# Attention probabilities normalised on VectorE instead of ScalarE, in a two-layer hybrid encoder step

**Trace summary.** How to read it: one execution, slowest core, us unless ns; L and a number is a source line. 1 busy time by engine, 2 the same in 40 slices (tenths; PEclk the granted TensorE clock), 3 DMA queues, 4 the chain that set the end, 5 groups by cost and what they waited for, 6 DMA issues and landing times.

```text
span 2540.2 us, 62352 instructions
## 1 busy us (share of the span) xinstructions
PE 2469.0 (97%) x24614; PEld 2342.0 (92%) x24614; DVE 1184.7 (47%) x2168; ACT 630.2 (25%) x1235; POOL 1342.0 (53%) x1780
## 2 busy tenths in 40 slices
PE   8998999999999999999999989999999999999998
PEld 7997888899979999999999978888999899999998
DVE  5357884644465322121443678736444753121224
ACT  4122344322242211011230233443221422010112
POOL 7634443521157766666775444434222577666665
PEclk9999999999999999999999999999999999999999
DMA  5212122301154222222242222232112532222221
GB/s 208 94 40 91 64 70 94 116 29 42 42 174 152 83 84 83 83 83 83 83 149 75 64 83 67 70 112 80 42 42 81 169 126 79 84 84 83 85 83 68
DMA packets 67687, 223.75 MB, mean 88 GB/s; under 512 B 8736, under 2 KB 9632, under 8 KB 66432
## 3 DMA queue, kind: packets, MB, share of 16 engines
q1 hardware_dynamic: 44496, 159.08, 18.5%
q10 hardware_dynamic: 22960, 61.34, 7.1%
HBM read 190.25 MB, written 29.03 MB: 86 GB/s over the span
## 4 chain that ended last, share of the span: by engine, by line
PE 88%; DVE 4%; DVEq 2%; issue 2%; ACT 2%; ACTq 1%; DMA 1%; POOL 0%; SPq 0%
PE dense L566 73%; PE mix L566 14%; DVEq L1751 2%; ACT region_b L1170 1%; PE mix L1000 1%; DVE region_b L2051 1%; POOL w_lo L553 0%; DVE region_b L2171 0%; DMA region_b<-region_b 0%; DVE x L2069 0%; ACT x L1170 0%; DVE region_b L2083 0%; PE dense L1000 0%; ACTq L1192 0%; ACTq L1243 0%
## 5 line engine op out<-in xcount | busy, mean ns | idle before, releaser
L549 POOL TENSOR_SCALAR w_hi<-w_raw 128x512 fp32r<-128x512 f32 x592 | 378.3, 657 | 1152.9 <-PE dense L566 905.4
L553 POOL TENSOR_TENSOR w_lo<-w_raw,w_hi 128x256 fp32r<-128x256 f32 x1184 | 963.6, 844 | 24.7
L566 PE MATMUL dense<-in_hi,w_hi 128*128 128x288 f32 x2432 | 679.9, 294 | 10.4 <-DVE in_lo L1860 5.1
L566 PE MATMUL dense<-act_hi,w_hi 128*128 128x288 f32 x2272 | 674.4, 307 | 15.7 <-POOL w_lo L553 12.3
L566 PE MATMUL dense<-in_lo,w_hi 128*128 128x288 f32 x2432 | 678.4, 294 | 0.0
L566 PE MATMUL dense<-act_lo,w_hi 128*128 128x288 f32 x2272 | 649.5, 297 | 0.0
L566 PE MATMUL dense<-act_hi,w_lo 128*128 128x288 f32 x2272 | 536.4, 297 | 0.0
L566 PE MATMUL dense<-in_hi,w_lo 128*128 128x288 f32 x2432 | 522.5, 296 | 0.0
L566 PEld LDWEIGHTS dense<-in_hi,w_hi 128*128 128x128 f32 x2432 | 458.0, 188 | 13.0 <-DVE in_lo L1860 6.3
L566 PEld LDWEIGHTS dense<-act_hi,w_hi 128*128 128x128 f32 x2272 | 432.7, 190 | 32.4 <-DVE act_lo L1769 11.3
L566 PEld LDWEIGHTS dense<-in_lo,w_hi 128*128 128x128 f32 x2432 | 458.5, 189 | 0.0
(11 more groups left out here) (199 smaller groups left out, 2469.1 us busy)
## 6 DMA issues: line engine op xcount, KB each, us to landing
w_raw<-in_stream SPq DMA_DIRECT2D x296, 512.0 KB, 3.3
region_b<-gate_scratch ACTq DMA_DIRECT2D x48, 288.0 KB, 3.1
gate_scratch<-region_b ACTq DMA_DIRECT2D x36, 288.0 KB, 2.3
x_scratch<-x ACTq DMA_DIRECT2D x2, 2304.0 KB, 14.6
y_scratch<-y_mix ACTq DMA_DIRECT2D x2, 2304.0 KB, 7.6
y_mix<-y_scratch ACTq DMA_DIRECT2D x2, 2304.0 KB, 10.2
x<-x_scratch ACTq DMA_DIRECT2D x2, 2304.0 KB, 9.0
gate_scratch<-region_a ACTq DMA_DIRECT2D x12, 288.0 KB, 2.1
```

Of the source, the lines that this page charges most:

```text
L549: hi = nc.gpsimd.tensor_scalar(w_hi[:, v, c], w_raw[:, s, c], 1.0, 1.0, ALU.mult, ALU.mult)
L553: lo = nc.gpsimd.tensor_tensor(w_lo[:, v, c], w_raw[:, s, c], w_hi[:, v, c].bitcast(F32), ALU.subtract)
L566: return nc.tensor.matmul(out, lhsT, rhs, start=start, stop=stop, skip_group_check=True)
```

**Timings so far.**

| quantity | before |
|---|---|
| median of 3 runs | 2545.41 us (2542.25 to 2546.09) |
| profiled execution, own time / span | 2542.25 us / 2540.2 us |
| TensorE matmul busy | 2469.0 us (97%) |
| VectorE busy | 1184.7 us (47%) |
| ScalarE busy | 630.2 us (25%) |
| GpSimd busy | 1342.0 us (53%) |
| chain that ended last, by engine | TensorE 88%, VectorE 4%, its queue 2%, ScalarE 2% |

**Task.**

```python
def dsa_block(q, qi, wi, k_all, v_all, ki_all, limit, topk):
    dots = jnp.einsum('bqhd,bsd->bqhs', qi.astype(F32), ki_all.astype(F32))
    score = jnp.einsum('bqhs,bqh->bqs', jax.nn.relu(dots), wi.astype(F32)) * INDEX_SCALE
    ...
    _, idx = lax.top_k(score, topk)
    ...
    logits = jnp.einsum('bqcgd,bqncd->bqcgn', qg, k_sel.astype(F32)) * (SA_HEAD_DIM ** -0.5)
    logits = jnp.where(valid[:, :, None, None, :], logits, -jnp.inf)
    p = jax.nn.softmax(logits, axis=-1)
    o = jnp.einsum('bqcgn,bqncd->bqcgd', p, v_sel.astype(F32))
```

**Patch.** The reciprocal of the row sums is followed on VectorE by a drain and a multiply of the probabilities in place, which signals TensorE. ScalarE's scaled copy, its place in ScalarE's program and the semaphore between the two engines are gone.

```diff
@@ semaphores
-        at_scores, at_logits, at_exp, at_sums, at_probs = ...
+        at_scores, at_logits, at_exp, at_probs = ...
@@ ScalarE
-                def probs(run):
-
-                    b, half = run // 8, run % 2
-                    n, keys = (P, (b + 1) * P) if b < 4 else (C, T)
-                    act.wait_ge(at_sums, l * 40 + (run + 1))
-                    op(prob[0:n, half, 0:keys], prob[0:n, half, 0:keys], ACT.Copy,
-                       scale=stat[0:n, half, 3:4]).then_inc(at_probs, 1)
-
                 exps(0, 1)
-                probs(0)
-                probs(1)
...
                         for r in (run + 2, run + 3):
                             exps(r // 8, r % 8)
-                        for r in (run + 2, run + 3):
-                            probs(r)
...
                     if run > 32:
                         out_head(run - 1)
-                    if 31 < run < 39:
-                        probs(run + 1)
...
                         out_head(31)
                         exps(4, 0)
-                        probs(32)
@@ VectorE, normalised(run)
                     dve.wait_ge(at_exp, l * 40 + (run + 1))
-                    v.reciprocal(stat[0:n, half, 3:4], stat[0:n, half, 2:3]).then_inc(at_sums, 1)
+                    v.reciprocal(stat[0:n, half, 3:4], stat[0:n, half, 2:3])
+                    settle()
+                    v.tensor_scalar(prob[0:n, half, 0:keys], prob[0:n, half, 0:keys], stat[0:n, half, 3:4], None,
+                                    ALU.mult).then_inc(at_probs, 1)
```

More of the change, by code:

```diff
@@ L436, in build @@
         ix_pe, ix_act, ix_dve = sem("ix_pe"), sem("ix_act"), sem("ix_dve")
-        at_scores, at_logits, at_exp, at_sums, at_probs = sem("at_scores"), sem("at_logits"), sem("at_exp"), sem("at_sums"), sem("at_probs")
+        at_scores, at_logits, at_exp, at_probs = sem("at_scores"), sem("at_logits"), sem("at_exp"), sem("at_probs")
         at_turned, at_values = sem("at_turned"), sem("at_values")
```

**Forecast.** TensorE, busy for 97% of the span, was taken to bound the kernel. About -2.5 us for the shorter hop, some +9 us on VectorE less about 2, and +2 us for slower matmuls gave about +6.5 us: 2552 us, range 2544 to 2563.

**After the run.** Slower: a run takes 0.74% more time than it did.

| quantity | before | after |
|---|---|---|
| median of 5 runs | 2545.41 us (2540.20 to 2546.09) | 2562.93 us (2557.35 to 2566.88) |
| ratio, 95% interval | | 1.0074 (1.0057 to 1.0090) |
| profiled execution, own time / span | 2542.25 / 2540.2 us | 2553.13 / 2551.2 us |
| prompt heads of layer 1 / layer 2, first transpose to the sample heads' first | 174.4 / 173.5 us | 182.2 / 182.2 us |

A forecast was written before the change was run, and what follows sets the result against it.

The forecast's parts named there:

- TensorE bounds the kernel and waits in attention only where probabilities are missing: Whole kernel: TensorE busy 97% of the span; attention transposes wait for probabilities or a free bank, six waits, 14.1 us.
- A pair's work on VectorE grows by 0.8 to 1.2 us: Attention, per pair of heads: added drains and multiplies lengthen VectorE's 0.23 us step by some 0.8 to 1.2 us.
- The price of 0.43 us for one multiply: VectorE's multiply at 512 keys: estimated 0.43 us from multiplies by constants, 0.29 us at 256 keys and 0.36 at 384.
- ScalarE's copy off the path gives back 2.5 us: Where TensorE waits in attention: one hop fewer and earlier output copies save 0.4 us in each of six waits, about -2.5 us.
- Only the one or two pairs ahead of each of the six waits count, some +9 us, less 2: VectorE's chains before TensorE's waits: earlier pairs add 0.8 to 1 us each, some +9 us; ScalarE slack takes about 2.
- 60 matmuls run slower after a wait, +2 us: TensorE after idling: 60 matmuls took 10.00 us after a wait and 7.80 us later, so 2 us were added.
- The strongest way to the other side, half of the 14.1 us gained: TensorE's six waits: if mostly ScalarE's order, with VectorE slack, nearly half goes, 2538 us; faster overall got 0.16.
- The sentence on a multiply of 0.7 us at 512 keys, towards 2562 us: VectorE's multiply: if it runs like the token shift, 0.7 us at 512 keys, VectorE paces more pairs, towards 2562 us.

**Why the prediction was wrong: the direction held, the pace of VectorE did not.**

The main cause of the outcome: between the prompt heads VectorE had 10.7 us of waiting left in 145 us, and the multiplies took it and went on. From then VectorE, not TensorE, sets the pace over most of the prompt stage (all of it but the last 33 us in layer 1, more than half in layer 2). The stage grew from 347.9 to 364.4 us over the two layers in the traces, 16.5 us (10.3 us in which TensorE was idle and 6.2 us of slower matmuls), beside 17.5 us by the medians. With ScalarE's copy kept and a multiply of dead data of the same size added to VectorE the kernel took 2562.60 us, beside 2562.93 us for the change itself.

- **TensorE bounds the kernel and waits in attention only where probabilities are missing.** True of before (14.1 us in six waits), but it was taken for the state after the change too. After, it waited 23.8 us in 23 places. The Trainium skill, "Trainium Kernel Development and Optimization", section "Best Practices", says not to judge the distance to roofline by matmul busy share; the traces agree in this much, that the share was 97% before and after while the span grew by 11.0 us and the prompt stage by 16.5.
- **A pair's work on VectorE grows by 0.8 to 1.2 us.** Right where GpSimd rests: at 256 keys the step for a pair went from 0.21 us (reciprocals to the next instruction, 293.39 to 293.60) to 1.02 us (293.56 to 294.58), +0.8. Too small where it works: at 512 keys the step took 1.94 and 2.05 us in two pairs, against 0.14 before (368.87 to 369.01), so +1.8 and +1.9. The price of 0.43 us for one multiply came from a multiply by constants that GpSimd had not touched; the eight multiplies of 512 keys in layer 1 had a mean of 0.73 us. A price read from a few rows of one engine leaves out what another engine at work does to it.
- **ScalarE's copy off the path gives back 2.5 us.** The hop did get shorter: from the reciprocal to the first transpose it took 1.37 us before and 0.74 us after (293.56 to 294.30). With no engine scaling the stage was 2.2 us shorter than before, near the forecast, but all of it in layer 1, so the match is partly luck. Together with the multiply little of it showed: the stage took 364.4 us with the change and 365.9 us with ScalarE's copy kept and the multiply added, and the medians differ by 0.3 us. ScalarE's busy time fell by 41.4 us, not 48.
- **Only the one or two pairs ahead of each of the six waits count, some +9 us, less 2.** This is the step that failed. It took the waits of before as the places where VectorE mattered. In the other pairs VectorE had little time to spare: 5.5 + 0.5 us of waits for TensorE and 4.7 us for ScalarE in about 14 pairs, less than one microsecond a pair (and 5.5 us of it in the last four pairs alone, after 370 us), while each pair was given 0.8 to 1.9 us. So pair after pair joined the chain. In layer 1 it ran on VectorE, its drains and starts from 236 us to 387 us after, but for two ScalarE instructions of 0.79 us each, and only the last pairs were TensorE's; in layer 2 it did so over more than half of the stage. Before, it went to VectorE only in the three stretches ahead of the waits. The sum needed was the added work of all 16 pairs less the slack, not a sum over the old waits. With the gain of 2.5 us taken off, the forecast had TensorE idle for 4.5 us more; it was idle for 10.3 us more in the prompt stage (14.2 to 24.4 us).
- **60 matmuls run slower after a wait, +2 us.** Right in kind, and a third of what came: the same matmuls kept TensorE busy for 340.0 us of the prompt stage instead of 333.7, +6.2 us. Most of it, 5.1 us, lay in layer 2, where the mean granted clock fell from 0.98 to 0.95. The clock is what parts slow from quick here: in the kernel before, the stretch of 10.00 us for 60 matmuls had a mean granted clock of 0.77 and the one of 7.80 us had 1.00; in the kernel after, 60 matmuls behind a wait took 9.90 us at 0.78 (1603.92 to 1613.82) and later ones 7.91 us at 1.00. In layer 1 the mean clock didn't fall (0.97 and 0.98), and the slower matmuls cost 1.2 us.
- **The strongest way to the other side, half of the 14.1 us gained.** It did not come. In the kernel without any scaling TensorE still waited 12.9 us for the reciprocals, in seven waits, so the waits of before were VectorE's, not those of ScalarE's order.
- **The sentence on a multiply of 0.7 us at 512 keys, towards 2562 us,** gave both the length and the time that were measured. Its reason was off: by form the multiply is slower by only 0.06 us (0.42 us at 384 keys where GpSimd rests, against 0.36 for the multiply by constants); it is stretched beside GpSimd's splits. Where the extra work on VectorE was a search on one tensor, as long as an unstretched multiply, the kernel took 2554.12 us instead of 2562.60. The range, up to 2563, held the measured 2562.93 by a hair, which is luck; the forecast of +6.5 us was little more than a third of the 17.5 us.

Two questions stay open. The split between bare length and stretch is 10.0 to 8.5 us by the medians, 13.3 to 4.7 by the stage of one trace each. And an arrangement that keeps GpSimd away from the multiplies of the change itself was not tried.

**What to carry to other kernels.**

Before work is moved to an engine whose results the bounding one needs again and again, add up its waits for others over the whole stage, not only where it ends a wait of the bounding engine: here 10.7 us of slack in 145 us of a stage was used up by 32 small operations a stage. Read the target's idle time without its drains and starts, since a busy share of 80% (116 of 145 us) was nearly full here. To TensorE's added waits add what its matmuls lose behind them: 6.2 us beside 10.3 us here. Price a copy-like VectorE operation twice, with GpSimd at rest and at work, as its rows show both.

**What the runs showed of the hardware that was not expected.**

TensorE showed two steady rates for the same stream of MLP matmuls at a full granted clock. For the kernel after, in a window of 40 us in each layer's MLP (matmul instructions, granted clock, DMA share, GB/s):

```profile
1100.00:1140.00 40.00, 40.00 (x310) 1.00 0.25 85
2240.00:2280.00 40.00, 40.00 (x306) 1.00 0.27 92
```

and for the kernel before:

```profile
1100.00:1140.00 40.00, 40.00 (x306) 1.00 0.28 92
2240.00:2280.00 40.00, 40.00 (x306) 1.00 0.24 80
```

The first layer's MLP (first to last start of its `in_hi,w_hi` matmuls) took 542.8 us before and 535.0 us after, 540.9 us with the multiply added and 541.3 us with the search added, 535.6 us with no engine scaling and 535.1 us with the change in the sample heads only; in the second layer it took 541 to 545 us in every trace. The code of that stage is the same. What chooses the rate is not known from these runs; it is 5 to 8 us in a span, up to nearly half the effect that was studied, so single spans must be compared stage by stage.

Other instructions of VectorE were stretched too: the token shift, which reads two tensors, took 0.82 us as a rule and up to 1.39 us in the kernel after (819 / 821 / 1391 ns for minimum, median and maximum, against 819 / 821 / 1012 ns before).
